# A two-layer transformer block in fp32: where the conditioning products run, and how the recurrent heads get their decay rows

## The edit

- At the start only four pieces of layer 0 (those of the first norm's shift and scale) are computed, unsplit and in four column groups. The other eight of layer 0 and the twelve of layer 1 come in fours ("quads"): one quad in each `prepare`, two in layer 0's `heads`, one in layer 1's. The four pieces of a quad are turned together. The bias is added after turning, by VectorE, and ScalarE copies the rows out of PSUM.
- The decay rows are made once per head (two matmuls, high and low part stacked at partitions 0 and 32) and copied to SBUF. GpSimd adds the diagonal mask. M units run head by head. Attention scores alternate between two banks, and the M unit's last combination on VectorE comes after the next attention unit's row maximum.
- Fewer warming matmuls in `prepare` (8, not 14).

```diff
+def quads_at_start():   return [0]
+def quads_in_prepare(layer):   return [1]
+def quads_in_heads(layer):   return [(0, 2), (1, 0)] if layer == 0 else [(1, 2)]
+def memory_tiles(layer):   return [2, 3, 0, 1] if layer == 0 else [2, 3]
...
 # TensorE, modulation
-                            if L == 0:
-                                pe.matmul(o[0:4, :], csplit[:, kk, :], w[0][:, k, :], start=kk == 0, stop=False)
-                                mm = pe.matmul(o[0:4, :], csplit[:, kk, :], w[1][:, k, :], start=False, stop=kk == KT - 1)
+                    w = tile()
+                        mm = pe.matmul(o[32 * k:32 * k + 32, :], cwide[:, 4 * half + k, :], w[:, k, :], start=half == 0, stop=half == 1)
+            def turn_modulation(L, q, rows):
+                for i in range(4):
+                    evacuated(pe, ("mod", L, q, i))
...
 # TensorE, prepare, after the latent up-projections
+                for q in quads_in_prepare(L):
+                    for i in range(4):
+                        modulation(L, q, i)
+                    turn_modulation(L, q, MODROW["prepare"])
-                keep_warm(("mlaH", L, 0), 14)
+                keep_warm(("mlaH", L, 0), 8)
...
 # TensorE, heads: six matmuls of every M unit go, two per head come
-                    for i, (part, mask) in enumerate((("CF", C_MF), ("CB", C_MB))):
-                        for n, c in enumerate((CH, CL)):
-                            pe.matmul(o[:, 0:nk], SELECT[0:4, h * P:(h + 1) * P], c[0:4, i, 0:nk], start=n == 0, stop=False)
-                        pe.matmul(o[:, nk - 256:nk], IDENT[:, :], MASKS[:, m0:m0 + 256], start=False, stop=True).then_inc(full, 1)
+                def decay_rows(h):
+                    for d in range(2):
+                        pe.matmul(o[:, :], SELECT[0:36, h * P:(h + 1) * P], CS[0:36, d, :], start=True, stop=True).then_inc(full, 1)
...
 # ScalarE, prepare, between the two squares of the latent heads
+                for q in quads_in_prepare(L):
+                    for i in range(4):
+                        modulation_row(L, q, i, MODROW["prepare"])
                 for t in range(NT):
                     evacuated(act, ("mlakv", L, t))
                 act.activation(KSQ[:, :, :, :], KR[:, :, :, 0:64], ACT.Square).then_inc(sem(f"mla_squares{L}"), 1)
...
 # ScalarE, heads, an M unit
-                            act.activation(e[:, 0:nk], o[:, 0:nk], ACT.Exp, bias=stab[:, i, t, h:h + 1]).then_inc(free, 1)
+                        if t:
+                            act.activation(EF[:, 0:t * P], rows[:, 0, 0:t * P], ACT.Exp, bias=stab[:, 0, t, h:h + 1])
+                        act.activation(EF[:, t * P:(t + 1) * P], DIAG[:, :], ACT.Exp, bias=stab[:, 0, t, h:h + 1])
+                        act.activation(EB[:, 0:nk], rows[:, 1, 0:nk], ACT.Exp, bias=stab[:, 1, t, h:h + 1])
...
 # GpSimd, an M unit
+                pool.tensor_tensor(DIAG[:, :], rows[:, 0, cols], TRI_F, ALU.add).then_inc(ready, 1)
+                pool.tensor_tensor(rows[:, 1, cols], rows[:, 1, cols], TRI_B, ALU.add).then_inc(ready, 1)
+                if t % 2:
+                    pool.memset(rows[:, 1, (t - 1) * P:t * P], NEG).then_inc(ready, 1)
```

More of the change, by code:

```diff
@@ L22 @@
+import math
 from contextlib import ExitStack
@@ L112, in query_tiles, with memory_tiles, decay_rows_for, quads_at_start @@
     return [0, 1, 2, 3] if layer == 0 else [2, 3]
+def memory_tiles(layer):
+    return [2, 3, 0, 1] if layer == 0 else [2, 3]
+def decay_rows_for(layer, unit):
+    first = unit[0] == "M" and unit[2] == memory_tiles(layer)[0]
+    return unit[1] + 1 if first and unit[1] + 1 < MH else None
 def mixer_units(layer):
     att = [("A", h, t) for t in query_tiles(layer) for h in range(AH + LH)]
-    mem = [("M", h, t) for t in query_tiles(layer) for h in range(MH)]
-    out = []
+    mem = [("M", h, t) for h in range(MH) for t in memory_tiles(layer)]
+    out, share = [], len(mem) / len(att)
     for i, u in enumerate(att):
+        if math.floor(i * share) > math.floor((i - 1) * share):
+            out.append(mem.pop(0))
         out.append(u)
[L122 to L130, removed]
+    assert not mem
+    return out
+def quads_at_start():
+    return [0]
+def quads_in_prepare(layer):
+    return [1]
+def quads_in_heads(layer):
+    return [(0, 2), (1, 0)] if layer == 0 else [(1, 2)]
+def modulation_steps(layer):
+    units = mixer_units(layer)
+    steps = [(quad, i) for quad in quads_in_heads(layer) for i in range(5)]
+    return {units[(n + 1) * len(units) // (len(steps) + 1)]: step for n, step in enumerate(steps)}
 def plan_banks():
     plan = BankPlan()
[L135 to L140, removed]
+    plan.add(("bias",), 7)
+    plan.add(("cond",), 6)
+    for q in quads_at_start():
+        for i in range(4):
+            plan.add(("mod", 0, q, i), 4 + i % 2)
+        plan.add(("modT", 0, q), 6)
     for L in range(DEPTH):
+        steps = modulation_steps(L)
         for k in range(KT):
@@ L160, in plan_banks @@
             plan.add(("mlaH", L, g), (g + 4) % 8)
+        for d in range(2):
+            plan.add(("C", L, 0, d), 7)
+        seen = 0
         for unit in mixer_units(L):
-            for part, b in ((("S", 0), ("T", 1), ("O", 2)) if unit[0] == "A" else
-                            (("CF", 3), ("CB", 4), ("S", 5), ("T", 6), ("O", 7))):
+            for part, b in ((("S", seen % 2), ("T", 2), ("O", 5)) if unit[0] == "A" else
+                            (("S", 3), ("T", 4), ("O", 6))):
                 plan.add((part, L, unit), b)
[L166 to L171, removed]
+            seen += unit[0] == "A"
+            if decay_rows_for(L, unit):
+                for d in range(2):
+                    plan.add(("C", L, decay_rows_for(L, unit), d), 7)
+            if unit in steps:
+                quad, i = steps[unit]
+                plan.add(("mod", *quad, i) if i < 4 else ("modT", *quad), 7)
         gs = (0, 1) if L == 0 else (1,)
@@ L233, in build @@
     plan = plan_banks()
-    pieces = modulation_pieces()
     tiles = moe_tiles()
@@ L334, in build @@
         SILF = view(scr, 0, NT, 512)
-        MODROW = view(scr, 0, 2, 512)
-        MODB = view(scr, 1024, 2, 512)
-        BIAS = ((hT[0:4, 0:4096], 0), (mix[0:4, 12288:14336], 4096))
+        MODROW = {"heads": view(scr, 0, 4, 512), "prepare": view(bigB, 1024, 4, 512)}
+        BIAS, COND = hT[0:2 * 6 * KT, 0:P], hT[0:2 * KT, P:2 * P]
         ident = cst[:, C_ID:C_ID + P]
@@ L444, in build, with load_modulation @@
         starts = {}
-        def load_modulation(L):
-            for i in range(12):
+        def load_modulation(L, q):
+            for i in range(4):
                 for half in range(2):
-                    src = kn(a["mod_w"][L], 4 * half, 4, 512 * i, 512)
-                    if L == 0:
[L451 to L455, removed]
+                    load(kn(a["mod_w"][L], 4 * half, 4, 2048 * q + 512 * i, 512), 4, 512, ("mod", L, q, i))
+        for q in quads_at_start():
+            load_modulation(0, q)
         for L in range(DEPTH):
@@ L463, in build @@
             load(kn(a["l_wukv"][L], 0, 1, 0, 512), 1, 512, ("mlakv", L, NT - 1))
-            if L == 0:
-                load_modulation(1)
+            for q in quads_in_prepare(L):
+                load_modulation(L, q)
+            for quad in quads_in_heads(L):
+                load_modulation(*quad)
             starts["out", L] = len(splits)
@@ L487, in build @@
         first_slot = N0 % RING
+        quad_order = [(0, q) for q in quads_at_start()] + [x for L in range(DEPTH) for x in [(L, q) for q in quads_in_prepare(L)] + quads_in_heads(L)]
         def slot_ap(slot, nk, n):
@@ L605, in groups, with diagonals_by @@
             return (0, 1) if L == 0 else (1,)
+        def diagonals_by(L, n):
+            return sum(3 if u[2] % 2 else 2 for u in [u for u in mixer_units(L) if u[0] == "M"][:n + 1])
         def paired(t, o):
@@ L682, in _, with diagonal @@
         def _(pool):
+            def diagonal(L, u, n):
+                _, h, t = u
+                ready = sem(f"diagonal_ready{L}")
+                rows, cols = DECAY[:, h % 2], slice(t * P, (t + 1) * P)
+                for d in range(2):
+                    evacuated(pool, ("C", L, h, d))
+                if n:
+                    pool.wait_ge(sem(f"decay_ready{L}"), 2 * n)
+                pool.tensor_tensor(DIAG[:, :], rows[:, 0, cols], TRI_F, ALU.add).then_inc(ready, 1)
+                pool.tensor_tensor(rows[:, 1, cols], rows[:, 1, cols], TRI_B, ALU.add).then_inc(ready, 1)
+                if t % 2:
+                    pool.memset(rows[:, 1, (t - 1) * P:t * P], NEG).then_inc(ready, 1)
             with nc.allow_non_contiguous_dma("small parameters"):
+                pool.memset(CS[:, :, :].bitcast(F32), 0.0).then_inc(sem("selected_cleared"), 1)
                 pool.dma_start(cst[:, :], consts).then_inc(sem("consts_loaded"), 16)
[L686 to L689, removed]
                 for L in range(DEPTH):
@@ L702, in _ @@
```

(142 more changed lines are left out.)

118 lines of the change are left out of this document (46 added, 72 removed).

## What the kernel has to compute

```python
mod_lat = (silu(c) @ mod_w[i] + mod_b[i])[:, None, :]      # 1024 -> 6*1024, two conditions
mod_ctx = silu(c_ctx) @ mod_w[i] + mod_b[i]
sh_a, sc_a, g_a, sh_f, sc_f, g_f = split(mod_lat, 6)
# modulate(x, g, shift, scale) = rmsnorm(x, g) * (1 + scale) + shift
o_lat, o_ctx = hybrid_mixer(modulate(x, norm_mix[i], sh_a, sc_a), ...)   # needs sh_a, sc_a first
x = x + g_a * o_lat                                                      # then g_a
x = x + g_f * ffn(modulate(x, norm_ffn[i], sh_f, sc_f))                  # then sh_f, sc_f, g_f
# one mLSTM head, forward direction (the backward one is its mirror):
dmat = where(tril, bcum[:, None] - bcum[None, :] + i[None, :], -inf)
w = exp(dmat - m_t) * (q @ k.T)
h = (w @ v) / max(|sum(w)|, exp(-m_t))
```

## Baseline

| | |
|---|---|
| time, median of 3 (range) | 2415.64 us (2413.76 to 2423.75) |
| profiled execution, its own time / span | 2421.88 us / 2420.0 us |
| busy: PE, DVE, ACT, POOL | 95%, 64%, 51%, 2% |
| loads from HBM | 481.95 MB, mean 200 GB/s |
| TensorE's mean granted clock | 0.956 |

### Its profile

How to read it: one execution, slowest core, us unless ns; L and a number is a source line. 1 busy time by engine, 2 the same in 40 slices (tenths; PEclk the granted TensorE clock), 3 DMA queues, 4 the chain that set the end, 5 groups by cost and what they waited for, 6 DMA issues and landing times.

```text
span 2420.0 us, 28737 instructions
## 1 busy us (share of the span) xinstructions
PE 2299.6 (95%) x10662; PEld 1793.1 (74%) x10662; DVE 1541.1 (64%) x1727; ACT 1241.6 (51%) x1233; POOL 43.7 (2%) x62
## 2 busy tenths in 40 slices
PE   4899899988999999999999799999999999999997
PEld 1489465676888888869656688787878787878886
DVE  5836544445434343264734678888888888888886
ACT  4634333334322223144333377777777777777774
POOL 5000000000000000000000000000000000000000
PEclk9999878799999999999968899999999999999999
DMA  9722243222222332112100389999999999999994
GB/s 320 254 95 74 71 174 140 70 70 88 87 104 88 103 103 79 52 56 90 70 1 1 105 295 365 333 367 328 369 333 362 334 363 334 360 335 360 348 355 165
DMA packets 249591, 483.96 MB, mean 200 GB/s; under 512 B 11012, under 2 KB 23844, under 8 KB 249388
## 3 DMA queue, kind: packets, MB, share of 16 engines
q1 hardware_dynamic: 245056, 478.84, 55.9%
q0 software_dynamic: 1840, 2.09, 0.4%
q10 hardware_dynamic: 2624, 2.11, 0.3%
HBM read 481.95 MB, written 1.05 MB: 200 GB/s over the span
## 4 chain that ended last, share of the span: by engine, by line
PE 84%; DVE 8%; ACT 3%; DMA 3%; issue 2%; SPq 0%; DVEq 0%; ACTq 0%
PE bank L749 23%; PE bank L751 22%; PE bank L750 22%; DMA ring<-in_mod_w 3%; PE bank L950 2%; PE bank L910 2%; PE bank L921 1%; PE bank L1073 1%; PE bank L780 1%; PE bank L935 1%; PE bank L924 1%; PE bank L913 1%; PE bank L1101 1%; DVE W2L L543 1%; PE bank L765 1%
## 5 line engine op out<-in xcount | busy, mean ns | idle before, releaser
L543 DVE TENSOR_TENSOR W2L<-ring,W2H 128x2048 fp32r<-128x2048 f32 x134 | 306.8, 2290 | 120.5 <-ACT W2H L538 120.5
L543 DVE TENSOR_TENSOR W0L<-ring,W0H 128x2048 fp32r<-128x2048 f32 x134 | 307.0, 2291 | 115.4 <-ACT W0H L538 115.4
L543 DVE TENSOR_TENSOR W1L<-ring,W1H 128x2048 fp32r<-128x2048 f32 x134 | 306.7, 2289 | 98.4 <-ACT W1H L538 98.4
L538 ACT ACTIVATE W2H<-ring 128x2048 fp32r<-128x2048 f32 x134 | 256.9, 1917 | 166.0 <-PE bank L751 153.6
L538 ACT ACTIVATE W1H<-ring 128x2048 fp32r<-128x2048 f32 x134 | 257.0, 1918 | 130.0 <-PE bank L751 122.0
L538 ACT ACTIVATE W0H<-ring 128x2048 fp32r<-128x2048 f32 x134 | 256.9, 1917 | 58.5 <-PE bank L751 51.4
L749 PE MATMUL bank<-W1H,TH 128*128 128x512 f32 x560 | 221.6, 396 | 7.4 <-DVE TL L1955 7.4
L749 PE MATMUL bank<-W2H,TH 128*128 128x512 f32 x560 | 225.1, 402 | 0.0
L751 PE MATMUL bank<-W2H,TL 128*128 128x512 f32 x560 | 218.3, 390 | 0.0
L751 PE MATMUL bank<-W1H,TL 128*128 128x512 f32 x560 | 218.2, 390 | 0.0
L750 PE MATMUL bank<-W2L,TH 128*128 128x512 f32 x560 | 218.2, 390 | 0.0
(11 more groups left out here) (343 smaller groups left out, 4218.7 us busy)
## 6 DMA issues: line engine op xcount, KB each, us to landing
ring<-in_moe_wg SPq DMA_DIRECT2D x112, 1024.0 KB, 6.1
ring<-in_moe_wu SPq DMA_DIRECT2D x112, 1024.0 KB, 6.7
ring<-in_moe_wd SPq DMA_DIRECT2D x112, 1024.0 KB, 6.9
ring<-in_mod_w SPq DMA_DIRECT2D x48, 1024.0 KB, 7.8
ring<-in_ffn_wg SPq DMA_DIRECT2D x14, 1024.0 KB, 5.1
ring<-in_ffn_wu SPq DMA_DIRECT2D x14, 1024.0 KB, 5.0
ring<-in_ffn_wd SPq DMA_DIRECT2D x14, 1024.0 KB, 5.0
ring<-in_w_in SPq DMA_DIRECT2D x16, 768.0 KB, 4.4
```

What stands on the lines that cost most here:

```text
L538: act.activation(hi, raw, ACT.Copy).then_inc(split_hi, 1)
L543: dve.tensor_tensor(lo, raw, hi.bitcast(F32), ALU.subtract).then_inc(split_lo, 1)
```

## Measured

Faster: a run takes 2.5% less time than it did.

The changed kernel takes 2355.95 us (median of 4, 2355.52 to 2356.72) against 2414.7 us (2411.61 to 2423.75): a ratio of 0.9751, 95% interval 0.9725 to 0.9777, 59 us less. Its profiled execution took 2356.24 us, with a span of 2354.4 us; the span of before was 2420.0 us, so the two traces are 65.6 us apart. The forecast was 2346 us, with a range of 2312 to 2376 us.

A forecast was written before the change was run, and what follows sets the result against it. The prediction took loads to bound the start and a nearly always busy TensorE layer 0's heads. Start -52, prepare +16, layer 0's heads -30, layer 1's heads -4 sum to -70 us, so 2346 us, range 2312 to 2376 us.

The forecast's parts named there:

- heads that give nothing: Heads stages: a case the range of 2312 to 2376 us was said to cover, beside prepare costing nothing.
- Layer 0's heads give 30 us, because matmuls leave a TensorE that is nearly always busy: Layer 0's heads: decay matmuls and four modulation pieces go, two wide matmuls per head return; 30 of 38 us counted.
- 11 us for the modulation pieces: Layer 0's heads: twelve pieces become eight, 4 x 2.8 = 11 us less.
- 27 us for the decay matmuls: Layer 0's heads: four decay groups of 34.6 us go, two wide matmuls per head, about 8 us, come back.
- these chains: Layer 0's heads: chains through VectorE and ScalarE will end some waits instead, so 30 of 38 us were counted.
- Prepare costs 8 us more in each layer: Prepare: a quad adds 11.3 us, fewer warming matmuls save 2.6 us; late tiles and square expected; 16 us in all.
- their bytes should cost nothing there: Later stages: tiles moved from the start load where DMA engines are a fifth to a half busy, at no cost.
- 2.6 us off for six fewer: Prepare: six warming matmuls fewer save 2.6 us, against 12.21 us of warming matmuls in layer 1 before.
- The start gives 52 us: Start, bound by loads: 16 of 24 weight tiles leave, 16.8 MB / 344 GB/s = 49 us; 52 us taken off.
- the missing split: Start: with no split to wait for after the last tile, 52 us were taken off instead of 49 us.
- Layer 1's heads give 4 us: Layer 1's heads: decay matmuls that go and the quad that comes nearly cancel, 4 us less.
- The way to the other side: Heads clock falls, M units wait for masks, prepare loses 15 us per layer: 2440 us; slower by over 0.5%: chance 0.02.

## Afterwards

### Why the prediction was near, and which steps of it missed

The forecast was 2346 us, 70 us off; measured were 59 us off, inside the range. That the total is near is luck: the two prepare stages lost 27 us more than forecast and the two heads stages gained 24 us more, and the larger part of that gain did not come from where the forecast put it. The range was said to cover heads that give nothing; by the forecast's own terms that is 2380 us, 4 us outside.

**The main cause.** The kernel is faster because attention scores got a second PSUM bank and the mLSTM unit's last combination moved behind the next row maximum. With these two undone, and everything else of the change kept, the kernel took 2406.72 us, a ratio to before of 0.9950 instead of 0.9751: they are worth about 48 of the 59 us, give or take 9. Fewer decay matmuls with the new unit order are worth about 20 us more, give or take 8 (1.0031 with the mLSTM units entirely as before, against 0.9950). The modulation part by itself gains nothing: left alone it gave 2423.75 us, 0.3% above the kernel before. These shares hold for taking the parts out in this order. The two reorderings were not timed in a kernel that keeps its decay matmuls, nor the heads' changes without the modulation part, so what each is worth with less of the rest is not shown.

**"Layer 0's heads give 30 us, because matmuls leave a TensorE that is nearly always busy": too small, and only part of the mechanism.** The stage got 46.7 us shorter: 6.3 us with the modulation part alone, 13.2 us more with the decay rows and the new unit order, and 27.2 us more with the second score bank and the later combination, for which the forecast had nothing. It had 11 us for the modulation pieces and 27 us for the decay matmuls, so without the two reorderings the removed matmuls gave 19.5 us, not 30. The work removed was not overrated: a fifth group of decay matmuls (4.0 us) was left out of the sum, and the eight stacked matmuls that came back took 5.2 us, not 8. TensorE was busy for 199.67 of 210 us before, but that did not mean that its work alone set the pace. In stretches of the trace the attention units ran in a ring of score, row maximum, exponential, next score, 2.7 us each at full clock, since one bank held all scores. TensorE's short waits for exponentials added up to only 9 us over the stage, but they went with a granted clock of 0.80, and at the lower level the filling matmuls last longer and look like load. The forecast named these chains as a limit on its gain; that the change loosens them it did not see, although both reorderings stand in the list of what changes. The clock was taken as given: the kernel with one bank and the early combination had a granted clock of 0.75 over the stage, the changed kernel 0.82, with the same matmuls, and TensorE was busy for 172.55 us in the one and 154.14 us in the other.

**"Prepare costs 8 us more in each layer": mis-sized, 21.6 and 21.2 us.** The order was right: four products, four copies, the square behind them, turns. That the last tiles come late the forecast said itself, but "their bytes should cost nothing there" failed. The ring has six slots, two of them hold the latent weights until their products are done, so the last four tiles are asked for only then, and the chain waits 10.2 us for them, at 259 to 387 GB/s. Behind that load stand both TensorE's turns and ScalarE's square, so in layer 0 VectorE's chain ended 14.8 us later after the stage's start, and the turned copies waited 6.8 us more for TensorE. With only half of that quad's tiles loaded (and half of its sum left out) prepare was 11.0 and 9.8 us longer than before, not 21.6 and 21.2, and the kernel took 2330.64 us. So about 11 us per layer are the wait and what it does to the clock, and the rest is close to the forecast. The warming matmuls were misread too: the forecast took 2.6 us off for six fewer, but the 12.21 us of its row are fourteen (28 records, two for each), so six are 5.2 us. The eight that were left took 9.41 us, at a granted clock of 0.73 in that stretch, so only 2.8 us came off. The wait also dropped TensorE to 1.2 GHz: the turns took 6.96 us, and 3.70 us without it. The Trainium skill, "TensorE: Matmul & The Clock Gate", section "HAM oscillation — how this bites in real kernels", tells of matmuls between waits for loads that start at the half clock each time; by that rule the turns should be slow here, and the trace agrees, with 0.50 granted from 222 to 232 us.

**"The start gives 52 us": close, 47.8 us.** The first wide product began at 60.87 us instead of 108.65 us. The last modulation tile landed 45.7 us earlier (42.7 against 88.5 us) against the 49 us that came of 16.8 MB at 344 GB/s. That rate is of a stretch that also holds the slower loading of the start: in the kernel before, from 42.7 to 88.5 us, 386 GB/s were loaded. The 3 us more for the missing split turned out as 2 us.

**"Layer 1's heads give 4 us": 11.7 us.** The same two overlaps work there too: with both undone the stage took 136.1 us, against 117.6 us, and so was 6.8 us longer than before the change. Against them stands the quad, which costs more than its matmuls at full clock: moving one more quad into each heads stage made the stages 22.3 and 16.8 us longer, and left the kernel at 2353.36 us.

**The way to the other side** (the granted clock falling to its lower level through both heads stages, waits for GpSimd's masks, 2440 us) did not come. The granted clock of layer 0's heads went from 0.80 to 0.82 and that of layer 1's from 0.75 to 0.84. The loss in prepare that it counted on, 15 us per layer, was exceeded.

**Still open.** In layer 0's prepare the turned copies could have begun at about 235.8 us and began at 242.6 us, behind eight warming matmuls that took 9.4 us at a low clock; in layer 1 they began 6.3 us after VectorE was done. Removing them was not tried. Which of the two overlaps is worth more was not settled, and the new unit order was not separated from the missing decay matmuls.

### What to carry to other kernels

TensorE was 94 to 95% busy in the heads stages before, at a granted clock of 0.75 and 0.80, and its amount of work was still not the only limit. In such a case look in the timeline for a short ring through other engines that repeats with each unit of work, and for the single buffer that closes it. Work that is deferred to a stage with idle DMA was not free here, as half of its loads could not be asked for early: count the ring slots held by what comes before it, not only the bytes. When a change has several parts, time each alone, since here the moved modulation gained nothing by itself and two small reorderings carried about 48 of the 59 us.

The Trainium skill, "TensorE: Matmul & The Clock Gate", section "HAM oscillation — how this bites in real kernels", reports of one thin matmul kernel, already reordered to keep the clock up, that a double buffer in PSUM gave no further gain. Here a second score bank was worth about 16 us, so that is to be measured anew where an exponential has to read the bank before the next matmul may write it.

### What the runs showed of the hardware

- Matmuls that only fill time do not always bring the clock back at once. With no wait for tiles in front, eight warming matmuls after a run of turns with two columns each still took 9.77 us (1.22 us each) at a granted clock of 0.73, as against 12.21 us for fourteen (0.87 us each) in layer 1 of the kernel before.
- A turn (128 x 128 by two columns) costs as much as a wide product in column groups: the 16 turns of a quad took 3.70 us at the higher clock (0.23 us each) and 6.96 us at the lower, and the quad's 32 products of 512 columns in four column groups 7.05 us (0.22 us each).
- GpSimd's mask addition on 128 x 128 took 0.455 us. The chain of waits in layer 0's heads shows GpSimd's two additions once, in front of the first mLSTM unit, and none of TensorE's waits there ends with GpSimd.
